# Gate rows of prior tokens as fp32 column strips, a final norm by token, and shorter gate steps in a decoder layer

**Trace summary.** How to read it: one execution, slowest core, us unless ns; L and a number is a source line. 1 busy time by engine, 2 the same in 40 slices (tenths; PEclk the granted TensorE clock), 3 DMA queues, 4 the chain that set the end, 5 groups by cost and what they waited for, 6 DMA issues and landing times.

```text
span 401.4 us, 6542 instructions; the slowest of 8 cores (397.5 to 401.4 us)
## 1 busy us (share of the span) xinstructions
PE 382.1 (95%) x2860; PEld 349.2 (87%) x2860; DVE 120.6 (30%) x283; ACT 93.1 (23%) x208; POOL 18.5 (5%) x34
## 2 busy tenths in 40 slices
PE   0998999999999999999999999999999999999991
PEld 0886869989987777798998899999999999999990
DVE  0668400148962432300103432213132120001104
ACT  0464543224634435321121201032000000101100
POOL 1000010004600000000000100000000000000000
PEclk9999998999999999999999999999999999999997
DMA  7999095325780000493597456999998888890001
GB/s 150 340 291 314 26 296 213 108 95 211 238 278 19 0 2 0 132 336 110 172 333 229 164 211 225 319 337 350 324 288 297 275 273 289 287 272 0 2 2 56
DMA packets 14273, 78.93 MB, mean 197 GB/s; under 512 B 2676, under 2 KB 3076, under 8 KB 6180
## 3 DMA queue, kind: packets, MB, share of 16 engines
q1 hardware_dynamic: 14244, 78.50, 59.4%
HBM read 76.61 MB, written 2.13 MB: 196 GB/s over the span
## 4 chain that ended last, share of the span: by engine, by line
PE 90%; DMA 5%; DVE 2%; SPq 2%; issue 1%; ACT 0%; DVEq 0%
PE pair L662 55%; PE pri L703 10%; DMA xt_raw<-x_prior_t 5%; PE pair L676 4%; PE pri L601 4%; PE pri L716 4%; PE aux L565 2%; PE pri L590 2%; PE pri L687 2%; PE aux L619 2%; PE aux L796 1%; PE aux L813 1%; SPq L501 1%; SPq L498 1%; DVE xt_lo L1269 1%; PE aux L724 1%
## 5 line engine op out<-in xcount | busy, mean ns | idle before, releaser
L662 PE MATMUL pair<-xn,slot_a 128*128 128x136 f32 x736 | 91.0, 284 | 0.0
L662 PEld LDWEIGHTS pair<-xn,slot_a 128*128 128x128 f32 x736 | 88.2, 193 | 2.0 <-issue 1.9
L577 PE MATMUL pri<-wk_raw,xt_raw 128*128 128x256 f32 x64 | 16.0, 416 | 9.1 <-DMA wk_raw<-blocks 9.1
L1087 ACT ACTIVATE sq<-x 128x272 f32<-128x272 f32 x3 | 1.3, 430 | 99.9 <-DVE x L1339 99.9
L577 PEld LDWEIGHTS pri<-wk_raw,xt_raw 128*128 128x128 f32 x64 | 13.5, 212 | 11.3 <-issue 9.1
L662 PE MATMUL pair<-xn,slot_d 128*128 128x136 f32 x192 | 23.1, 280 | 0.0
L662 PEld LDWEIGHTS pair<-xn,slot_d 128*128 128x128 f32 x192 | 22.5, 190 | 0.2 <-issue 0.2
L703 PE MATMUL pri<-kw_hi,xd_hi 128*128 128x512 f32 x56 | 22.7, 405 | 0.0
L703 PE MATMUL pri<-kw_lo,xd_hi 128*128 128x512 f32 x56 | 21.9, 392 | 0.0
L703 PE MATMUL pri<-kw_hi,xd_lo 128*128 128x512 f32 x56 | 21.8, 390 | 0.0
L1331 DVE TENSOR_SCALAR hx<-pair 128x272 f32<-128x272 f32 x16 | 7.1, 442 | 41.5 <-PE pair L662 41.5
(11 more groups left out here) (333 smaller groups left out, 561.0 us busy)
## 6 DMA issues: line engine op xcount, KB each, us to landing
slot_a<-blocks SPq DMA_DIRECT2D x33, 1024.0 KB, 6.2
slot_d<-blocks SPq DMA_DIRECT2D x10, 1024.0 KB, 7.2
slot_e<-blocks SPq DMA_DIRECT2D x8, 1024.0 KB, 6.9
slot_c<-blocks SPq DMA_DIRECT2D x5, 1024.0 KB, 8.0
xnat<-x_prior SPq DMA_DIRECT2D x7, 512.0 KB, 13.2
slot_k<-blocks SPq DMA_DIRECT2D x3, 1024.0 KB, 7.8
slot_n<-blocks SPq DMA_DIRECT2D x3, 1024.0 KB, 6.6
xt_raw<-x_prior_t SPq DMA_DIRECT2D x5, 512.0 KB, 12.4
```

The costliest lines, as they stand in the source:

```text
L577: last = mm(pri[j % 2][:, blk * WC:(blk + 1) * WC], xt_raw[:, j, k, :], wk_raw[:, blk, k * WC:(k + 1) * WC], start=(k == 0), stop=(k == KT ...
L662: last = mm(pair[e % 2][:, u, 0:TO], w[:, at:at + P], x[:, k0 + k, :], start=(first and k == 0), stop=(final and k == KT - 1))
```

**Timings so far.**

| what | value |
|---|---|
| time, median of 3 runs | 402.63 us (402.57 to 402.97) |
| the profiled execution's own time | 403.19 us |
| its span (slowest of 8 cores) | 401.4 us, cores 397.5 to 401.4 |
| TensorE busy (PE) | 382.1 us, 95% |
| VectorE (DVE), ScalarE (ACT), GpSimd (POOL) busy | 120.6, 93.1, 18.5 us |
| PE's first product of keys starts at | 9.13 us |
| last block of the down projection ends at | 391.98 us |
| issue of the last output transfer, before the span ends at 401.4 us | 398.19 us |

**Computes.**

```python
xn = rmsnorm(x, norm_attn); proj = xn @ w_in        # q, k, v, output gate, mLSTM gates i and f, attention q k v, merge gates
h, C, n, m = mlstm_chunked(hq, hk, hv, i_log, logf, C0, n0, m0)
branch_b   = swa_prompt(...) or swa_sample(...)      # 1024 prompt tokens; 8 samples of 8 tokens with a cache
x = x + (sigmoid(ga) * branch_a + sigmoid(gb) * branch_b) @ w_out
x = x + square(relu(rmsnorm(x, norm_mlp) @ w_up)) @ w_down
y = rmsnorm(x, norm_final)
```

**Change tried.** The gate rows of the prior tokens are made in fp32 from the unsplit tokens, with 32 weight columns in one of four column strips of the array, in two steps R 0 and R 1, instead of from hi and lo parts. Their turn to token order (G1) becomes seven transposes and a sum over the strips on VectorE. In G2, sums over later tiles are made on VectorE ahead of one product. The samples' attention values are made in strips and turned in a new step S4. The MLP norm's factor is applied to the up projection. The final norm is taken by token: the sums have one column, y is transposed, scaled and stored by token. Tile 6's keys get a PSUM bank of their own, the first halves are read from arrays that hold them contiguously, and y's output leaves in three transfers.

```diff
 def make_order():
-    order = [("K0", 0), ("K0", 1), ("K", 0), ("K", 1), ("K", 2), ("own",), ("K", 3), ("norm", 0), ("K", 4), ("norm", 1)]
-    order += [("KL",)] + [("K", j) for j in range(5, NPRI)] + [("rows",)]
+    order = [("K0", 0), ("K0", 1), ("K", 0), ("K", 1), ("R", 0), ("K", 2), ("K", 3), ("own",), ("R", 1), ("KL",)]
+    order += [("K", 4), ("norm", 0), ("K", 5), ("K", 6), ("rows",)]
     order += [("b", 0), ("x", "G1"), ("b", 1), ("prev", 0), ("x", "G2"), ("prev", 1), ("x", "G3"), ("b", 2)]
...
     steps = ["A1 0", "S1", "A2 0", "A1 1", "A3 0", "A2 1", "A1 2", "A3 1", "A2 2", "A1 3", "A3 2", "A2 3", "S2", "A3 3",
-             "S3", "N", "M1", "M2"]
+             "S3", "N", "S4", "M1", "M2"]
...
     for b in range(B_OUT, B_LAST):
         order += [("b", b)]
-        if b == B_UP + 6:
+        if b == B_UP + UP_LATE - 1:
             order += [("msq",)]
-    return order + [("t", 0), ("sum", 0), ("t", 1), ("sum", 1), ("sum", 2), ("fin",)]
+    return order + [("t", 0), ("t", 1), ("fin",)]
...
-            def load_prior(j, ks=slice(0, KT), count=None):
-                dst = x6[:, ks, :] if j == NPRI - 1 else xt_raw[:, j, ks, :]
-                sp_q.dma_start(dst, xpT_d[j][:, ks, :]).then_inc(count or xp_in[j], 16)
-            def load_keys(n, at, count):
-                sp_q.dma_start(wk_raw[:, n, at], blocks_d[n][:, at]).then_inc(count, 16)
+            def load_prior(j):
+                dst = x6[:, :, :] if j == NPRI - 1 else xt_raw[:, j, :, :]
+                sp_q.dma_start(dst, xpT_d[j]).then_inc(xp_in[j], 16)
+            def load_first_half(half):
+                ks, at = (LOW_K, HIGH_K)[half], slice(half * BLK // 2, (half + 1) * BLK // 2)
+                sp_q.dma_start(xt_raw[:, 0, ks, :], xp0_d[half]).then_inc((half_x_in, xp_in[0])[half], 16)
+                sp_q.dma_start(wk_raw[:, 0, at], wk0_d[half]).then_inc(wk_in[half], 16)
             sp_q.dma_start(cst[:, 0:N_FIRST], cst_d[:, 0:N_FIRST]).then_inc(first_in, 16)
-            load_prior(0, LOW_K, half_x_in)
-            load_keys(0, slice(0, BLK // 2), wk_in[0])
-            load_prior(0, HIGH_K)
-            load_keys(0, slice(BLK // 2, BLK), wk_in[1])
+            load_first_half(0)
...
-            for made, at in ((y_dve, slice(Y_POOL, KT)), (y_pool, slice(0, Y_POOL))):
-                sp_q.wait_ge(made, 1)
-                sp_q.dma_start(y_d[:, at, :], sq[:, at, :]).then_inc(out_dma, 16)
-            sp_q.wait_ge(out_dma, 16 * 11)
+            sp_q.wait_ge(y_dve, 1)
+            sp_q.dma_start(y_d[:, 0:D // 2], y_tok[:, 0:D // 2]).then_inc(out_dma, 16)
+            sp_q.wait_ge(y_dve, 2)
...
+            def prior_rows(half):
+                pe.wait_ge(wg_in, 16)
+                pe.wait_ge(consts, 1)
+                pe.wait_ge(xt_gain, (FP32_K + 2, NPRI)[half])
+                groups = (((0, xt_raw[:, 0:4]),), ((0, xt_raw[:, 4:6]), (2 * P, x6[:, :, :].unsqueeze(1))))[half]
+                for to, x in groups:
+                    n = x.shape[1]
+                    for k in range(KT):
+                        at = k * COLT % P
+                        out = aux[half][at:at + COLT, to:to + n * P].rearrange("p (j t) -> p j t", j=n)
+                        last = mm(out, wg_raw[:, k, :], x[:, :, k, :], start=(k < P // COLT), stop=(k >= KT - P // COLT))
+                last.then_inc(pri_rows_made, 1)
             def gate_rows():
-                pe.wait_ge(wg_lo_done, 1)
-                pe.wait_ge(xt_lo_done, NPRI)
-                pe.wait_ge(consts, 1)
-                for out, js in ((aux[0], slice(0, 4)), (aux[1], slice(4, NPRI))):
-                    n_js = js.stop - js.start
-                    to = out[0:4 * MH, 0:n_js * P].rearrange("p (j t) -> p j t", j=n_js)
-                    for n, x in enumerate((xt_hi, xt_lo)):
-                        for k in range(KT):
-                            mm(to, wg[:, k, :], x[:, js, k, :], start=(n == 0 and k == 0), stop=(n == 1 and k == KT - 1))
...
@@ -731,9 +756,7 @@
                 n = NPRI * MH
                 g = aux[1][:, 0:n].rearrange("p (j h) -> p j h", h=MH)
                 mm(g, c("ltri"), lf[:, 0:NPRI, :], start=True, stop=False)
-                for j in range(1, NPRI):
-                    mm(g[:, 0:j, :], ones[:, :], lf[:, j, :].unsqueeze(1).broadcast_to([P, j, MH]), start=False,
-                       stop=(j == NPRI - 1))
+                mm(g, ones[:, :], later[:, 0, 0:NPRI, :], start=False, stop=True)
                 mm(aux[1][:, n:n + 2 * MH].rearrange("p (j h) -> p j h", h=MH), c("utri"), lf[:, NPRI:NPRI + 2, :],
                    start=True, stop=True)
...
@@ -833,10 +856,18 @@
             def smp_values():
                 pe.wait_ge(aux_read, AUX_AT["S2"] + 1)
                 for kv in range(NKV):
+                    out, at = aux[0][COLT * kv:COLT * kv + COLT, 0:HD], slice(COLT * kv, COLT * kv + COLT)
+                    mm(out, spT[:, at], cv[:, kv * HD:(kv + 1) * HD], start=True, stop=False)
+                for kv in range(NKV):
+                    out, at = aux[0][COLT * kv:COLT * kv + COLT, 0:HD], slice(COLT * kv, COLT * kv + COLT)
+                    last = mm(out, spTn[:, at], vk_smp[:, kv * HD:(kv + 1) * HD], start=False, stop=True)
+                return last
+            def smp_values_turn():
+                for kv in range(NKV):
                     p, half = divmod(kv, 2)
-                    out = aux[0][HD * half:HD * half + HD, p * 32:p * 32 + 32]
-                    mm(out, cv[:, kv * HD:(kv + 1) * HD], spT[:, kv * 32:kv * 32 + 32], start=True, stop=False)
-                    last = mm(out, vk_smp[:, kv * HD:(kv + 1) * HD], spTn[:, kv * 32:kv * 32 + 32], start=False,
+                    at = slice(COLT * kv, COLT * kv + COLT)
+                    last = mm(aux[p][HD * half:HD * half + HD, 0:COLT], o_s[at, :], c("ident")[at, at], start=True,
                               stop=True)
                 return last
...
-                if n:
+                if name == "M2":
+                    pe.wait_ge(aux_read, n - 1)
+                elif n:
                     pe.wait_ge(read_of(name), n)
...
+            def token_sums(u, ready):
+                if u:
+                    pe.wait_ge(x3_sq, ready)
+                else:
+                    pe.wait_ge(x3_folded, ready)
+                first, last_u = u == 0, u == KT - 1
+                mm(aux[0][:, 0:1], sq[:, u, 0:TP], ones[:, 0:1], start=first, stop=last_u)
+                for at in range(0, P, COLT):
+                    last = mm(smp_sum[at:at + COLT, :], sq[:, u, YS_T:TO], ones[:, 0:1], start=first, stop=last_u)
+                return last
+            def y_turn(u):
+                tr(pri[u // 4][:, u % 4 * P:(u % 4 + 1) * P], xn[:, u, 0:TP], P)
...
                 elif s[0] == "KL":
-                    key_rest_products(NPRI - 2)
-                    key_rest_products(NPRI - 1).then_inc(k_lo_used, 1)
+                    for j in REST_FIRST:
+                        last = key_rest_products(j)
+                    last.then_inc(k_lo_used, 1)
+                elif s[0] == "R":
+                    prior_rows(s[1])
...
                 elif s[0] == "own":
                     pe.wait_ge(consts, 1)
                     pe.wait_ge(own_folded, 3)
-                    column_sums(pair[1][:, 1, 0:TO], sq[:, 0, :]).then_inc(own_ss, 1)
+                    column_sums(pair[0][:, 0, 0:TO], sq[:, 0, :]).then_inc(own_ss, 1)
                 elif s[0] == "rows":
                     pe.wait_ge(cst_in, 16)
...
-                elif s[0] == "sum":
-                    i = s[1]
-                    if i == 0:
-                        pe.wait_ge(x3_folded, 2)
-                        pe.wait_ge(mlp_rs, 1)
-                    else:
-                        pe.wait_ge(x3_sq, LAST + i)
-                    for u in ((0, 1), (KT - 2,), (KT - 1,))[i]:
-                        last = mm(aux[0][:, 0:TO], ones[:, :], sq[:, u, :], start=(u == 0), stop=(u == KT - 1))
-                    if i == 2:
-                        last.then_inc(fin_ss, 1)
+                elif s[0] == "fin":
+                    pe.wait_ge(dve_out, group_of(B_LAST) - B_OUT)
+                    token_sums(0, 4)
+                    pe.wait_ge(smp_read, AUX_AT["Q7"] + 1)
+                    pe.wait_ge(aux_read, AUX_AT["M7"] + 1)
+                    pe.wait_ge(x3_g, LAST)
+                    for u in range(KT // 2):
+                        y_turn(u)
+                    token_sums(KT - 1, LAST + 2).then_inc(fin_ss, 1)
+                    pe.wait_ge(xg_f, 2)
+                    for u in range(KT // 2, KT):
+                        y_turn(u)
+                    for u in range(KT):
+                        at = u // 2 * COLT
+                        last = mm(aux[1][at:at + COLT, u % 2 * P:(u % 2 + 1) * P], xn[:, u, YS_T:TO], c("ident"),
+                                  start=True, stop=True)
+                    last.then_inc(y_turned, 1)
...
-            def gate_weights():
```

(174 more changed lines are left out.)

65 lines of the change are left out of this document (33 added, 32 removed).

**Effect.** Run time went down by 2.2%.

| what | before | after |
|---|---|---|
| time, median of 4 runs | 402.60 us | 393.52 us (393.01 to 393.86) |
| ratio, 95% interval | | 0.9776 (0.9758 to 0.9794) |
| the profiled execution's own time, its span | 403.19, 401.4 us | 393.69, 391.9 us |
| TensorE busy | 382.1 us | 376.3 us |
| last plain fp32 product of keys ends, median of 8 cores | 24.74 us | 24.04 us |

So 9.1 us went: 2.2 us ahead of the first block, 3.1 between the blocks, 1.65 more on the five cores that took longest there, 0.5 in the last units and 2.2 behind them.

What follows compares the result with a forecast made beforehand. From 9 us to the last block TensorE's work was taken to set the end, with the serial chain behind it; 8.3 us in the body, 3 behind the last block and 0.5 between the last units gave 11.8, so 390.8 us (387.8 to 395.0).

Steps and rivals of the forecast that it cites:

- gate rows of prior tokens: from 32 fp32r products to strips: Ahead of the first block: 6.48 us of 32 products become 3.3 us in strips, saving 3.2 us.
- wait for the own squares: Ahead of the first block: TensorE's 1.4 us wait for the folded squares falls away, their sum coming two tiles later.
- gates to token order: In G1: nine full products, 2.19 us, become seven transposes and two products, about 1.2 us.
- sums over later tiles: In G2: six products, 1.34 us, become one, saving 1.1 us.
- samples' values: Samples' attention values: 16 instructions, 2.4 us, become about 0.8 us in strips with the extra turn, saving 1.6 us.
- column sums between the last units: Between the last units: two column sums save 0.5 us.
- behind the last block: Of 9.4 us after the last block, 3 us go, with reciprocal, neighbours and multiplication of sums nearly vanishing on two columns.
- contiguous halves: First halves read from contiguous arrays: at most some tenths of a us gained.
- the sum ahead of the first block: Ahead of the first block: 3.2 us from shorter gate rows and the 1.4 us wait falling away, both counted as gained.
- The way to slower: Prior gate rows' strips don't overlap at 512 columns, 14 us, plus some 6 us of TensorE stalls: 405 us; chance 0.03.

**Why the prediction came out right, with one step that failed.**

The forecast was 390.8 us, in a range of 387.8 to 395.0; measured were 393.5 us. That TensorE's work sets the time from 9 us to the last block held, and so did the mechanism of nearly every term. The sum named 11.8 us, and 9.1 came. Main causes of the 9.1 (by the stages of the two profiled executions, which differ by 9.5): fewer and shorter products on TensorE between the first block and the last (3.1 us), a fall of its clock that no longer happens on five of eight cores (1.65 us), a shorter chain behind the last block (2.2 us) and in the last units (0.5), and 2.2 us ahead of the first block.

| term | forecast, us | measured, us |
|---|---|---|
| gate rows of prior tokens: from 32 fp32r products to strips | 3.2 | 6.48 - 3.36 = 3.1 |
| wait for the own squares | 1.4 | gone, but other waits of 1.7 to 3.7 by core came in |
| gates to token order | 1.0 | 2.19 - 1.11 = 1.1 |
| sums over later tiles | 1.1 | 1.34 - 0.22 = 1.1 |
| samples' values | 1.6 | 1.84 - 0.74 = 1.1 |
| column sums between the last units | 0.5 | 0.5 |
| behind the last block | 3 | 9.4 - 7.2 = 2.2 |
| contiguous halves | some tenths | 0.7 at the end of the plain products |
| granted clock | not in the sum | 1.65 on five of eight cores |

**The step that failed** is the sum ahead of the first block, where the forecast said that shorter gate rows save 3.2 us and that a wait of 1.4 us for the folded squares falls away, and counted both as gained. Before, 6.5 us of gate rows stood between the last keys and the own gate rows and hid how late the own norm was made; moved forward, they left TensorE to stand 1.72 us for it. The list of the change puts the norm's step behind tile 4's keys, so ScalarE takes its square root at 54.0 us of values ready at 44.3. With that step put ahead of the keys' rests, the wait was gone on all eight cores and nothing took its place; the mean span was 389.6 us, where 391.2 is estimated for the change as made on the same chip. With tile 2's lo part made earlier as well, the cores' mean span was 388.5 us, on another chip, instead of 390.9. In that kernel the stretch from the last plain product to the own gate rows is 31.1 us on seven of eight cores, 4.3 less than before; the change as made got 1.4 of the 4.3. The forecast had said 4.6; the stage gave 2.2, of which 0.7 came from an earlier end of the plain products.

**A term that was missing.** In the kernel before, right behind the nine products that turned the gates to token order, the granted clock fell to 0.50 for a few us on five of eight cores, and the next block took 5.48 us instead of 3.90. Nothing idled: PE was busy in 2.00 of 2.00 us. The row that shows it was at hand before the prediction, and was not in its sum. That the forecast came out in its range is in part luck: without these 1.65 us the time would have been about 395.2 us, an estimate, just above the stated range, and the terms that the sum did name gave 7.2 of their 11.8 us: 1.4 ahead of the first block, 3.1 between the blocks, 0.5 in the last units and 2.2 behind them. Seven of those products read 16 rows. With 128 rows read (zeros in 112), and nothing else changed in the kernel before, all eight cores took 313.1 us from the first block to the last units instead of 313.4 or 315.1, and the time fell from 402.8 to 401.1 us, a ratio of 0.9971 (0.995 to 0.9993). In the changed kernel, with the old stretch of 16-column products put back, 16 rows (which leave out three quarters of the channels of these gates) brought the fall back on one of six cores in the profiled execution; over all executions 21 of 54 cores had a mean clock of 0.995 or less, and with 128 rows none of 32. So the 16-row operands are shown to belong to it; the change took them away because its strips fill all 128 rows. Whether they do it without the 16-column products ahead was not tried, nor why a core falls in one execution and not in the next. The Trainium skill, "TensorE: Matmul & The Clock Gate", Part 1, says that the gate has two levels and that a monitor of how busy the array has been sets it. The levels agree with the 0.50 and 1.00 here; before this fall PE was busy all the time by the profile, with products over few rows.

**Terms that were mis-sized.** The samples' values were taken at the sum of the instructions' busy times, 2.4 us; they overlap, and the chain shows 1.84. Behind the last block the forecast took 3 us off, and 2.2 came: the time to the store's issue fell by 2.8 us, and the span then ended 3.8 us after that issue and not 3.2. There were three stores where there were two; whether that is the reason was not tried. Between the blocks the lines of the three steps add up to 3.3 us less, while the whole stretch shortened by 3.1; the 0.2 was not traced.

**The way to slower did not come.** It needed strips that don't overlap at 512 columns, 14 us for the prior rows, and 6 us of stalls; that would be 390.8 + 10.7 + 6 = 407.5 us by its own terms, not the 405 that it gave. Eight products over 512 columns took 1.92 us, 0.24 each, where a full-width fp32 product over 256 columns took 0.50 (16.0 us for 32). The Trainium skill, "TensorEngine Tiling (Array Packing)", Tiling Modes, has 128x32 as four tiles that work independently, and the trace agrees: twice the columns in half the time is four at once. Of its stalls only waits for the gate weights came, 0.2 to 1.4 us on three of eight cores, and none from the longer gate chain on VectorE: the first block starts right behind the own gate rows, and from there to the last units TensorE waits for nothing.

**What to carry to other kernels.**

When work is moved forward out of a dense stretch, ask what it was hiding: list who makes the next operand and where that step stands in each engine's own order, and move it along. In a program on all cores, compare stages core by core: two values of one stage on otherwise equal cores can point to the clock, as 313.4 and 315.1 us did here, and the slowest core pays. A term of a sum is to be taken from the chain, not from busy times of instructions that overlap.

**What the runs showed of the hardware.**

- Small fp32 products over 16 rows went before a fall of the granted clock to 0.50. It shows on 82 of 206 cores of the kernel before (mean clock of 0.990 or less, median span 400.45 us against 398.5 of the rest), though PE stayed busy. With 128 rows read instead, it was 1 of 74.
- Even without the fall, seven products over 16 rows cost about 0.3 us more than over 128 (313.4 and 313.1 us for the stage; 311.4 and 311.1 in the changed kernel).
- Fp32 products in 32-column strips ran four at a time also over 512 columns: 0.24 us each.
- Operations of VectorE on two columns took 0.16 us and came every 0.2; the reciprocal on two columns 0.17, on 136 columns 1.00.
- The same 512 and 256 KB halves, read from arrays that hold them without gaps, let the plain products end 0.6 to 1.0 us earlier, on medians of eight cores; no whole time was shown to fall by it.
